# Attention of a three-layer block: value products in three F32R passes with the values stationary, a fused mask and row maximum, and a residual that waits in DRAM

### What is the reference?

```python
def block(args):
    qn, qr, start = args
    s = jnp.einsum('bqhd,bkhd->bhqk', qn, k_nope) + jnp.einsum('bqhr,bkr->bhqk', qr, k_rope)
    s = s.astype(jnp.float32) * scale
    q_pos = start + jnp.arange(QBLOCK, dtype=jnp.int32)
    s = jnp.where(key_pos[None, :] <= q_pos[:, None], s, -jnp.inf)
    p = jax.nn.softmax(s, axis=-1).astype(v.dtype)
    return jnp.einsum('bhqk,bkhv->bqhv', p, v)
```

### What does the change do?

Four things change, all in the attention.

1. `weigh`: the values are split into `VTH` and `VTL` (key blocks 0 to 2), the turned probabilities into `PTH` and `PTL`. For each key block j one wide product covers all query blocks that see it (512, 384 and 256 columns), in three passes. Key block 3, which only query block 3 sees, stays one F32 product (`VT3`, `PT3`). To make the columns lie side by side, `turned` writes the blocks by key block (`turned_row`). New on DVE are `values_low` (three a group) and `turned_low` (three a head), new on ACT the copy to `PT3`.
2. `row_max`: one `tensor_tensor_reduce` adds a 512 wide mask `neg_w`, negates and takes the minimum, writing back to PSUM; `exps` then scales by -1.
3. `scale_rows`: one reciprocal for several blocks.
4. SBUF for the new tiles is taken from `X`: tiles 1 to 7 are written to DRAM (`x_keep`) before the attention and read back after its last head; waits are added for both.

At a group's end both halves of `rope_dve` now stand behind out_lo(3); before, the first stood ahead of it.

```diff
+            act.wait_ge(*at("mlp1", "dn", 36))
+            act.dma_start(x_keep, X[:, 1:KD]).then_inc(ff_sem("x_parked"), 16)
...
                 def turned(h, blocks):
                     for b in blocks:
                         act.wait_ge(*att("a_pt", 16 * i + 4 * h + b + 9))
                         act.wait_ge(*att("a_pv", 4 * i + h + 1))
-                        act.activation(PT[:, rows(b)], ps[:, 4 + b % 2, 0:(b + 1) * P], ACT.Copy).then_inc(att("a_ptc", 0)[0], 1)
+                        if b == 3:
+                            act.activation(PT3[:], ps[:, 5, 3 * P:4 * P], ACT.Copy).then_inc(ff_sem("pt3_done"), 1)
+                        act.activation(turned_row(PTH[:], b), turned_blocks(b), ACT.Copy).then_inc(att("a_ptc", 0)[0], 1)
...
+                if not more:
+                    act.dma_start(X[:, 1:4], x_keep[:, 0:3]).then_inc(ff_sem("x_unparked_0"), 16)
+                    act.dma_start(X[:, 4:KD], x_keep[:, 3:KD - 1]).then_inc(ff_sem("x_unparked_1"), 16)
...
                         dve.wait_ge(*att("a_qk", t + 1))
-                        dve.tensor_tensor(dg, dg, neg_t[:], ALU.add).then_inc(att("a_mask", 0)[0], 1)
-                        dve.wait_ge(*att("a_mask", t + 1))
-                        dve.tensor_reduce(small[:, 100 + b:101 + b], ps[:, b, 0:(b + 1) * P], AX, ALU.max, negate=True)\
-                            .then_inc(att("a_max", 0)[0], 1)
+                        dve.sem_inc(att("a_qk_seen", 0)[0], 1)
+                        dve.tensor_tensor_reduce(sc, sc, neg_w[:, (3 - b) * P:T], -1.0, 3.0e38, ALU.add, ALU.min,
+                                                 small[:, 100 + b:101 + b]).then_inc(att("a_max", 0)[0], 1)
...
+                values_low(range(2))
                 row_max(0, range(TB))
                 scale_rows(0, range(TB))
+                values_low((2,))
                 for h in range(1, 4):
                     row_max(h, (0, 1))
+                    turned_low(h - 1, (0, 1))
                     if h >= 2:
                         out_lo(h - 2)
                     scale_rows(h, (0,))
                     row_max(h, (2,))
+                    turned_low(h - 1, (2, 3))
                     scale_rows(h, (1, 2))
                     row_max(h, (3,))
                     scale_rows(h, (3,))
                 out_lo(2)
-                if more:
-                    rope_dve(i + 1, 0)
+                turned_low(3, (0, 1))
+                turned_low(3, (2, 3))
                 out_lo(3)
...
                         pe.wait_ge(*att("a_pm", t + 1))
                         pe.wait_ge(*att("a_ptc", t + 1))
+                        pe.wait_ge(*ff("a_ptl", t + 1))
...
-                    for b in range(TB):
-                        pe.wait_ge(*att("a_ptc", 16 * i + 4 * h + b + 3))
-                        for j in range(b + 1):
-                            mm = pe.matmul(ps[:, 6, b * P:(b + 1) * P], VT[:, j, h * P:(h + 1) * P],
-                                           PT[:, rows(b)][:, j * P:(j + 1) * P], start=j == 0, stop=j == b)
...
+                    def weighed(v, p, start=False):
+                        for j in range(3):
+                            mm = pe.matmul(ps[:, 6, j * P:4 * P], v[:, j, cols], p[:, 4 * j * P:(3 * j + 4) * P],
+                                           start=start and j == 0, stop=True, skip_group_check=True)
+                        return mm
...
+                    weighed(VTH, PTH, start=True)
+                    weighed(VTL, PTH)
+                    pe.wait_ge(*ff("pt3_done", 4 * i + h + 1))
+                    pe.matmul(ps[:, 6, 3 * P:4 * P], VT3[:, cols], PT3[:], start=False, stop=True, skip_group_check=True)
+                    pe.wait_ge(*ff("a_ptl", 16 * i + 4 * h + 6))
+                    mm = weighed(VTH, PTL)
```

More of the change, by code:

```diff
@@ L136, in build_program @@
         rst, a_rst = place("rst", [P, 2, T], F32)
-        X, _ = place("X", [P, KD, T], F32)
+        X, a_x = place("X", [P, KD, T], F32)
+        x_keep = nc.dram_tensor("x_keep", (P, KD - 1, T), F32).ap()
         XH, a_xh = place("XH", [P, KD, T], F32R)
@@ L208, in build_program, with turned_row @@
         QN, _ = place("QN", [P, 4, T], F32, base + 4 * TILE)
-        VT, _ = place("VT", [P, TB, 512], F32, base + 8 * TILE)
+        VTH, _ = place("VTH", [P, 3, 512], F32R, base + 8 * TILE)
+        VTL, _ = place("VTL", [P, 3, 512], F32R, a_x + TILE)
+        VT3, _ = place("VT3", [P, 512], F32, base + 11 * TILE)
         TRIANGLE = TB * (TB + 1) // 2 * P
         PM, _ = place("PM", [P, 2, TRIANGLE], F32, base + 12 * TILE)
-        PT, _ = place("PT", [P, TRIANGLE], F32, base + 17 * TILE)
+        PTH, _ = place("PTH", [P, TRIANGLE], F32R, base + 17 * TILE)
+        PTL, _ = place("PTL", [P, TRIANGLE], F32R, a_x + 4 * TILE)
+        PT3, _ = place("PT3", [P, P], F32, a_x + 6 * TILE + 1024)
+        def turned_row(t, b):
+            return bass.AP(t.tensor, t.offset + b * P, [t.ap[0], [3 * P, min(b + 1, 3)], [1, P]])
         QS, _ = place("QS", [P, 4, T], F32R, base + 20 * TILE)
@@ L222, in build_program @@
         swap_t, _ = place("swap_t", [P, P], F32, base + 27 * TILE)
+        neg_w, _ = place("neg_w", [P, T], F32, a_x + 7 * TILE)
         neg_t, _ = place("neg_t", [P, P], F32, base + 27 * TILE + 512)
@@ L275, in build_program @@
             "u_fl": ("yb_evac", 8), "root_2": ("ch_done", 2), "d_scaled": ("v_part", 36),
+            "a_ptl": ("mu_mm", 1), "pt3_done": ("mu_done", 1), "vt_low": ("var_mm", 1),
+            "x_parked": ("r_row", 1), "x_unparked_0": ("r_diag", 4), "x_unparked_1": ("pads", 2),
+            "neg_wide": ("ln_inv", 2),
             "h_tb": ("lam_abs", 2), "h_pt": ("lam_e", 1),
@@ L320, in at, with turned_blocks @@
             return sig(n, what), value + sum(signals(m, what) for m in stages[:stages.index(n)])
+        def turned_blocks(b):
+            n = min(b + 1, 3)
+            return ps[:, 4 + b % 2, 0:n * P].rearrange("p (j t) -> p j t", j=n)
         def half_at(c, j=1):
@@ L1149, in values_out @@
                         act.wait_ge(halves, half_at(2 * i + c + 1, 1))
-                    act.activation(VT[:, b], ps[:, 4 + b], ACT.Copy).then_inc(att("vt_done", 0)[0], 1)
+                    act.activation(VTH[:, b] if b < 3 else VT3[:], ps[:, 4 + b], ACT.Copy).then_inc(att("vt_done", 0)[0], 1)
             def head_group(i, more=True):
@@ L1495, in _, with residual @@
                     dve.tensor_tensor(ML[:, t], M[:, t], MH[:, t].bitcast(F32), ALU.subtract).then_inc(s_("ml_done"), 1)
-            def residual(n, c, per, banks_free, m, after, banks=(0, 1, 2, 3) * 2, closed=None):
+            def residual(n, c, per, banks_free, m, after, banks=(0, 1, 2, 3) * 2, closed=None, parked={}):
                 xs = sig(n, "x")
@@ L1983, in out_lo, with values_low, turned_low @@
                                       ALU.subtract).then_inc(att("al_done", 0)[0], 1)
+                def values_low(blocks):
+                    for b in blocks:
+                        dve.wait_ge(*att("vt_done", 4 * i + b + 1))
+                        dve.tensor_tensor(VTL[:, b], ps[:, 4 + b], VTH[:, b].bitcast(F32), ALU.subtract)\
+                            .then_inc(ff_sem("vt_low"), 1)
+                def turned_low(h, blocks):
+                    dve.wait_ge(*att("a_pv", 4 * i + h + 1))
+                    if blocks[-1] == 3:
+                        dve.wait_ge(*att("a_ptc", 16 * i + 4 * h + 6))
+                        pair = [[P, 2], [3 * P, 3], [1, P]]
+                        lo, hi = (bass.AP(v.tensor, v.offset + 2 * P, [v.ap[0]] + pair) for v in (PTL[:], PTH[:].bitcast(F32)))
+                        dve.tensor_tensor(lo, ps[:, 4:6, 0:3 * P].rearrange("p n (j t) -> p n j t", j=3), hi, ALU.subtract)\
+                            .then_inc(ff_sem("a_ptl"), 2)
+                        return
+                    for b in blocks:
+                        dve.wait_ge(*att("a_ptc", 16 * i + 4 * h + b + 3))
+                        dve.tensor_tensor(turned_row(PTL[:], b), turned_blocks(b), turned_row(PTH[:], b).bitcast(F32),
+                                          ALU.subtract).then_inc(ff_sem("a_ptl"), 1)
+                values_low(range(2))
                 row_max(0, range(TB))
                 scale_rows(0, range(TB))
+                values_low((2,))
                 for h in range(1, 4):
                     row_max(h, (0, 1))
+                    turned_low(h - 1, (0, 1))
                     if h >= 2:
@@ L1996, in head_group @@
                 out_lo(2)
-                if more:
-                    rope_dve(i + 1, 0)
+                turned_low(3, (0, 1))
+                turned_low(3, (2, 3))
                 out_lo(3)
                 if more:
-                    rope_dve(i + 1, 1)
+                    for p in range(2):
+                        rope_dve(i + 1, p)
             for p in range(2):
                 rope_dve(0, p)
+            dve.sem_inc(ff_sem("a_ptl"), 2)
+            dve.wait_ge(*ff("x_parked", 16))
```

(3 more changed lines are left out.)

27 lines of the change are left out of this document (18 added, 9 removed).

### Where does the old version spend its time?

One profiled execution on the slowest core, in us unless ns is written; L12 is line 12 of the kernel. 1 busy time (PEld: TensorE's weight loads), 2 busy tenths in 40 slices (PEclk: granted clock), 3 DMA queues, 4 the chain that ended last, 5 costly groups with the idle time before them and its releaser, 6 DMA issues.

```text
span 2167.1 us, 29887 instructions
## 1 busy us (share of the span) xinstructions
PE 2140.4 (99%) x11302; PEld 1812.5 (84%) x11302; DVE 1466.3 (68%) x2030; ACT 999.3 (46%) x1372; POOL 941.6 (43%) x262
## 2 busy tenths in 40 slices
PE   8999999999999999999999999999999999999998
PEld 6888888888898898788788898898788888898897
DVE  6999998767556467888968556467666515556462
ACT  5353554524343345666656243344566524343343
POOL 2444455544553544333324554554412244553552
PEclk9999999999999999999999999999999999999999
DMA  5333332422222233222222233332312222333331
GB/s 201 98 107 107 107 113 87 141 97 97 97 98 98 98 105 111 72 78 59 58 78 92 97 104 97 98 108 70 103 53 63 74 79 96 97 98 98 102 112 69
DMA packets 229746, 206.88 MB, mean 95 GB/s; under 512 B 13952, under 2 KB 218368, under 8 KB 229504
## 3 DMA queue, kind: packets, MB, share of 16 engines
q1 hardware_dynamic: 227904, 201.46, 29.7%
q10 hardware_dynamic: 1728, 3.83, 0.5%
HBM read 196.35 MB, written 2.10 MB: 92 GB/s over the span
## 4 chain that ended last, share of the span: by engine, by line
PE 82%; issue 13%; POOL 3%; DVE 1%; DMA 0%; ACT 0%; POOLq 0%; SPq 0%; ACTq 0%; DVEq 0%
PE ps L2049 15%; PE ps L2050 15%; PE ps L2051 15%; PE ps L2263 6%; PE ps L2261 6%; PE ps L2262 6%; POOL w_lo L650 3%; PE ps L2084 3%; PE ps L2083 3%; PE ps L2082 3%; PE ps L2607 2%; PE ps L2568 1%; PE ps L2596 1%; PE ps L2703 1%; PE ps L2705 1%
## 5 line engine op out<-in xcount | busy, mean ns | idle before, releaser
L650 POOL TENSOR_TENSOR w_lo<-raw,w_hi 128x2048 fp32r<-128x2048 f32 x144 | 694.8, 4825 | 926.7 <-ACT w_hi L702 907.3
L702 ACT ACTIVATE w_hi<-raw 128x2048 fp32r<-128x2048 f32 x144 | 275.9, 1916 | 528.5 <-PE ps L2051 352.9
L2049 PE MATMUL ps<-FH,w_hi 128*128 128x512 f32 x528 | 208.3, 395 | 0.0
L2050 PE MATMUL ps<-FL,w_hi 128*128 128x512 f32 x528 | 208.3, 395 | 0.0
L2051 PE MATMUL ps<-FH,w_lo 128*128 128x512 f32 x528 | 208.2, 394 | 0.0
L2049 PE MATMUL ps<-XH,w_hi 128*128 128x512 f32 x512 | 203.2, 397 | 0.0
L2050 PE MATMUL ps<-XL,w_hi 128*128 128x512 f32 x512 | 202.0, 395 | 0.0
L2051 PE MATMUL ps<-XH,w_lo 128*128 128x512 f32 x512 | 202.0, 395 | 0.0
L663 POOL TENSOR_TENSOR w_lo<-raw,w_hi 128x1024 fp32r<-128x1024 f32 x39 | 107.6, 2758 | 198.3 <-ACT w_hi L893 198.3
L1606 DVE TENSOR_TENSOR ps<-ps,rst 128x1024 f32<-128x1024 f32 (+1 forms) x52 | 55.4, 1066 | 171.1 <-PE ps L2051 122.1
L1342 DVE SCALAR_TENSOR_TENSOR ps<-UP,vec,ps 128x512 f32<-128x512 f32 x224 | 148.6, 744 | 0.0
(11 more groups left out here) (438 smaller groups left out, 5854.9 us busy)
## 6 DMA issues: line engine op xcount, KB each, us to landing
raw<-in_w SPq DMA_DIRECT2D x64, 512.0 KB, 4.3
raw<-in_mlp_w_up SPq DMA_DIRECT2D x64, 512.0 KB, 4.4
raw<-in_mlp_w_down SPq DMA_DIRECT2D x64, 512.0 KB, 4.3
raw<-in_w_in SPq DMA_DIRECT2D x56, 512.0 KB, 4.6
raw<-in_mla_w_o SPq DMA_DIRECT2D x16, 512.0 KB, 4.7
raw<-in_w_b_out SPq DMA_DIRECT2D x16, 384.0 KB, 4.1
raw<-in_w_a_out SPq DMA_DIRECT2D x8, 512.0 KB, 4.4
raw<-in_w_o SPq DMA_DIRECT2D x8, 512.0 KB, 3.9
```

What stands on the lines that cost most here:

```text
L650: pool.tensor_tensor(w_lo[:, s], raw[:, s], w_hi[:, s].bitcast(F32), ALU.subtract)\
L702: act.activation(w_hi[:, s], raw[:, s], ACT.Copy).then_inc(hi_done, 1)
L2049: pe.matmul(dst, his[k], xh[k], start=start and k == 0, stop=False)
L2050: pe.matmul(dst, his[k], xl[k], start=False, stop=False)
```

### How fast was the old version?

| | |
|---|---|
| profiled execution, its own time | 2168.88 us |
| its span, first to last instruction | 2167.1 us |
| PE busy | 2140.4 us (99%), 11302 instructions |
| DVE / ACT / POOL busy | 68% / 46% / 43% |
| granted TensorE clock, mean | 0.999 |
| moved by DMA | 206.88 MB, mean 95 GB/s |
| attention, four groups, first score to the last copy of an output | 1552.5 to 1731.2 us |

### What did the forecast say?

PE was taken to set the pace; after the change a 7.14 us loop of DVE, ACT and PE. Four groups at +.4 gave +1.7: 2168.88 + 1.7 = 2170.6, on the median 2171.1; predicted 2171.0, 8 in 10 between 2164.5 and 2178.

### Did it help?

The edit hardly moved the run time (+0.31%).

The changed kernel took 2175.95 us (median of 8 runs, 2175.64 to 2176.73), the kernel before 2169.44 us (8 runs, 2168.69 to 2169.71): ratio 1.0031, 95% interval 1.0022 to 1.0040. That is 6.5 us slower, where I had forecast 2171.0 and gave "slower" a chance of .32. The profiled execution took 2176.28 us, its span 2174.5.

The account below looks back on a forecast made before the run.

Parts of the forecast that it names:

- the second rival: Fused mask-and-maximum on DVE and its accumulator reading cost .15 us more per block: 6.0 more, 2177.0 us; chance .24.
- the likeliest case: The sum as forecast, 2171.0 us, with its own range 2168 to 2175; chance .53.
- what costs nothing: Additions taken as free: copy to PT3, moved rotation, wide mask made before the first group's values, tiles of X through DRAM.
- The ring: DVE, ACT and PE waiting for one another in attention heads 2 and 3: 7.14 us a head, above PE's own 6.34.
- Head 1: First head of a group, starting from rest: later transposes of blocks 2 and 3 less the shorter weigh, +.2 us.
- Weigh: PE's product of probabilities and values: three F32R passes 1.59 plus one F32 product .22, 1.81 us instead of 2.23 a head.
- The .42: PE's saving in weigh, us a head; 16 x .42 = 6.7 us if nothing else sets the pace.
- The dear fused operation: Rival: DVE's fused mask-and-maximum with its reading costs the upper bound, 6.0 us more, 2177.0 us; chance .24.
- the half rate: Rival: DVE's fused mask-and-maximum streams at half the rate, 14.6 us more, 2185.6 us; chance .04.
- PE's saving coming through: Rival: the DVE and ACT loop stays under 6.34 us a head, so weigh's saving shows, 2162.7 us at best; chance .11.
- The park: Writing seven X tiles to DRAM: 4.4 us, covered by 11; as a rival it delays query weights, 2173.5 us, chance .08.
- The rotation: First half of rope_dve moved behind out_lo(3) at a group's end: claimed to cost and give nothing.

Follow-up runs that it names:

- the mask early: Changed kernel with the memset and copy that make neg_w moved on DVE ahead of the queries' first rotation: 2170.45 us, ratio to before 1.0007.
- one line moved: On the changed kernel with neg_w made earlier, block 3's row maximum put ahead of scaling blocks 1 and 2 on DVE: 2164.65 us, ratio to before .9979.

### Why was the prediction half right?

- **The step that failed** is the sentence "The wide mask is made by DVE before the first group's values come", under what costs nothing. It cost some 5 us: 5.07 in the traces, from the first score to the first weigh, and 5.5 between the medians (2175.95 less the 2170.45 with the mask early). I had checked when the mask is needed, and not what its copy would run beside. The earlier trace rows held the warning: a DVE row of 3.10 us where .7 is usual. I read it as a matter of products of two SBUF tensors, priced its going away, and did not ask which new instruction could stall in the same way. The trace before also had a row nearer to the copy, a product of one SBUF tensor and a constant (count, then least, median and longest ns of the line; the three rows at one place; POOL's row there):

```profile
L1379 DVE TENSOR_SCALAR VH<-V x12: 411/420/3003, 113.3 to 289.7; 128x512 fp32r<-128x512 f32 x12
160.05 3.67 DVE L1379 TENSOR_SCALAR VH<-V 128x512 fp32r<-128x512 f32 x3
158.14 4.63 POOL L650 TENSOR_TENSOR w_lo<-raw,w_hi 128x2048 fp32r<-128x2048 f32 x1 [6.51 <-ACT w_hi L702]
```

With one SBUF tensor read it took 3.00 us beside POOL's row instead of .42.

- The Trainium skill would have told: SBUF — State Buffer, Who interferes with whom, says that a copy too can take the port pair that DVE shares with GpSimd, and that the second to start waits for the whole of the other's instruction. The trace agrees: .16 us with POOL idle, 4.62 beside POOL's row, ending .09 after it. The same section says that a DVE instruction with at most one SBUF input, outside the two-port modes in which a copy takes that pair, does not contend; the low parts and the fused operations beside POOL's row of 1553.57 agree.
- **The range.** 2175.95 lies within 8 in 10 (2164.5 to 2178) only because the second rival had widened it; the likeliest case, on which the sum was made, ended at 2175. That the range holds is luck: the stall was in no term.
- **The ring** was right in its value: 7.14 forecast, 7.12 and 7.18 measured; PE waits .6 at most, before the transposes named. A group gave +.35 (7.12 + 7.18 less 6.76 + 6.75 is +.79; head 4 -.43; head 1 -.01), forecast +.4. Head 1 was mis-sized: I had +.2 for it. Its transposes of block 2 start 9.27 behind the group's first score instead of 8.95, .3 later where I had .5. Over the whole program the ring is what the kernel with the mask early shows: +1.6 in the traces from the first score on, and 2170.45 against the 2169.16 measured beside it, +1.3; forecast +1.7. Its composition was less right: two of its pieces have an equally long way beside them (the exponential of 384 columns beside the low parts of 768; PE and ACT beside out_lo). The distance from weigh 1 to 2 shows it too: head 2 of a group has no out_lo on DVE's way, and its ring is as long, 7.11 (the first maxima at 1613.43 and 1620.54). The sum showed the right length and the wrong places to cut.
- **Weigh**: 1.81 us forecast; the next head's scores start 1.81 behind it (1610.92 to 1612.73 with the mask early). The .42 show in head 4 at once (11.26 to its weigh, 11.69 before), and in heads 2 and 3 once the ring is cut.
- **The rivals.** The dear fused operation falls: 702 ns against the reduction's 692, its reading 142 as taken, and the next fused operation starts with the reading, not behind it. So does the half rate. The time lies near the second rival's 2177.0 by accident. PE's saving coming through (2162.7) needed one line moved: 2164.65.
- **The park.** Between 1517 and 1552 PE waited for the same two things as before, .3 each; the transfer landed 7.8 us after its issue, where I had 4.4 at the fastest rate, and the 11 us covered it. The load back delayed nothing that shows: DVE's additions to X waited for PE alone, 40.8 us in five waits before and after, and the end came .3 earlier, counted from the last weigh. Leaving it out alone was not tried.
- **The rotation** behind out_lo(3) cost nothing: from head 4's weigh to the next group's first it is 21.65 us after and 21.66 before. That sum hides head 1's later transposes behind the shorter weigh; but from the first query product behind the weigh to the next group's first score it is 8.36 after (1597.18 to 1605.54) and 8.45 before, without a wait.

### What carries over to other kernels?

Price where an added instruction runs, not only how long: a set-up copy of .2 us cost 5, because it started beside a long row of another engine and waited it out, and everything of the next stage stood behind it in order. In a ring of engines a sum along one way gives the pace, but before cutting a piece, find the way beside it that ends at the same join; the piece to move is one that can lie in a wait (two scalings into the wait for an exponential), and nothing that another engine waits for should be made later for it.

### What was not expected of the hardware?

- Beside POOL's product of 2048 columns, a DVE copy of 128 columns from SBUF to SBUF waited for its end (4.62 us instead of .16). A memset of the same size took .17, and subtractions and fused operations with one operand in PSUM ran at full speed.
- Idle times of 2.08 and 1.22 us on PE were followed by some 3.4 us at half the granted clock, which cost another .58 us on the way to the first weigh.
- The fused add and minimum (702 ns for 512 columns) costs 10 ns more than the bare reduction, and the reading of its accumulator (142 ns) lets DVE's next instruction start with it: both rows stand at 1560.96. From the start of a fused operation of 128 columns to ACT's exponential it is .45 us (1560.76 to 1561.21); with the reduction it was .41 (1555.38 to 1555.79).
